# Decay rows of mLSTM and SSM spread by transfers through a DRAM scratch in place of one-hot matmuls

## The chip, the cores and the metric

The kernel runs on one core of one Trainium2 chip. The time is what the device takes for one execution, in microseconds (us). A core has a matmul engine (TensorE, PE in the profile), VectorE (DVE), ScalarE (ACT), GpSimd (POOL) and SyncE (SP), each with an instruction stream of its own; they meet through semaphores. Transfers are issued from an engine's stream and run on 16 DMA engines.

## The reference

Two layers of a decoder trunk on 256 tokens of width 1024. Each layer projects its input, runs four token mixers side by side (mLSTM, SSM, dilated attention, GLA; four heads each), projects back, normalises, and then runs a mixture of 64 experts with one shared expert. The change touches the decay of the first two mixers:

```python
def step(carry, inp):                       # mLSTM, one chunk
    C, n, m = carry
    qc, kc, vc, lic, lfc = inp
    b = jnp.cumsum(lfc, -1)
    log_d = jnp.where(causal, b[..., :, None] - b[..., None, :] + lic[..., None, :], -jnp.inf)
    log_inter = b + m[..., None]
    m_t = jnp.maximum(log_inter, log_d.max(-1))
    w_inter = jnp.exp(log_inter - m_t)
    s = jnp.einsum('bhtd,bhsd->bhts', qc, kc) * jnp.exp(log_d - m_t[..., None])
...
acs = jnp.cumsum(a, axis=2)                 # SSM
seg = jnp.where(causal[:, :, None, None], acs[:, :, :, None] - acs[:, :, None, :], -jnp.inf)
cb = jnp.einsum('bclgn,bcsgn->bclsg', Cc, Bc)
y_diag = jnp.einsum('bclsgr,bcsgrp->bclgrp', cb[..., None] * jnp.exp(seg), xc)
...
for l in range(DEPTH):
    y = token_mixer(x, w_in[l], ...)
    x = layer_norm(ALPHA * x + y, ln1_g[l], ln1_b[l])
    y = moe(x, router_w[l], ...)
    x = layer_norm(ALPHA * x + y, ln2_g[l], ln2_b[l])
```

Both mixers multiply a score map by an exponential of a difference: one term depends on the row, the other on the column of the map.

## The kernel before

Every engine has its program written out by hand, layer by layer, and waits on named semaphores. A score map has the key positions on the partitions and the query positions along the row; since it is causal only 384 of 512 columns are kept. The term of the key is one number per partition (the columns in RC and nac), and ScalarE adds it as the bias of its exponential. The term of the query is a row of 256 numbers that all 128 partitions need. VectorE builds these rows for all heads at once, four partitions of MR for mLSTM and partitions 64 to 67 of R for SSM, and gives rows_ready.

`head_row` (lines 523 to 528) spreads one row: a matmul whose weights hold ones in the row of one head and zeros in the others, with the four rows as the moving operand, leaves the head's row on all partitions of a PSUM bank, and counts in bc_done. `decay_arg` (lines 1356 to 1364) on VectorE waits for it, adds or subtracts it to the causal mask in two pieces into one of two buffers E, and gives bc_read and arg_ready. ScalarE takes the exponential (`decay`, lines 1046 to 1050), and VectorE multiplies it onto the scores (`ml_prob`, `ssm_prob`).

TensorE's order is the loop over 14 units of the combined input projection (lines 742 and 746), numbered u; unit u is copied out of PSUM by ScalarE (`unit`, line 1034), which also frees one of two banks. The table `BETWEEN` puts the mixers' matmuls between the units: the mLSTM scores of two heads and their two rows after units 5 and 6, the SSM score maps, two SSM rows and the mLSTM application (lines 514 to 516) after unit 12, the other two SSM rows after unit 13. Then follow the attention product (lines 756 and 759), which needs the copy of unit 13, the GLA and SSM applications, and the output projection (line 787).

SP loads the weights of unit group after unit group into the two halves of stage, and beside them early pieces of the expert weights. With group 2 it loads two parts of the norm weights, spread over the partitions, into rowp: columns 0 to 2047 for the norm after the mixers, and the small ones behind. In layer 1 the first part waits for x2_ready, since VectorE still reads the old weights there.

```python
def head_row(bank, rows, h):
    r = slice(rows.start, rows.start + H)
    src = MR if rows.start == 0 else R
    pe.matmul(bank[:, 0:T], cst[r, CST["head"]][:, h * P:(h + 1) * P], src[r, :],
              start=True, stop=True).then_inc(bc_done, 1)
```

## Time and profile before

| | us |
|---|---|
| median of 3 runs | 1407.16 |
| range of the runs | 1404.0 to 1408.4 |
| the profiled execution, its own time | 1405.24 |
| its span, first to last instruction | 1403.0 |
| TensorE busy | 1372.9 (98%) |
| VectorE busy | 606.4 (43%) |
| ScalarE busy | 288.6 (21%) |

Times in the rows are counted from the start of the span. Layer 0 has its mixers from 0 to 160 us and its expert loop from 196 to 690; layer 1 follows in the same order. A row of the timeline gives the start, the time to the end of the last of its merged instructions, the engine, the line, the operation, what is written and read, the shape, the number of instructions, and in brackets the idle time of that engine just before it and who ended it. Successive rows overlap, because matmuls are pipelined. On SP's rows the duration is that of the issue; how long a transfer takes to land is shown with the transfers.

### The profile page before, as it was taken

Reading aid. Unit: us, or ns where it says so; the run is one execution under the profiler, and the core shown is the slowest. Engines: PE = TensorE matmul, PEld = TensorE weight load, DVE = VectorE, ACT = ScalarE, POOL = GpSimd, SP = SyncE. Lnnn points to the kernel's source line nnn. Section 1 sums busy time; section 2 is a strip of 40 time slices with the busy share of each in tenths; the row PEclk is TensorE's granted clock in tenths of the full one; section 3 lists DMA queues with packets and bytes.
Section 4 is the critical chain, followed back from the end, with each engine's and each line's share of the span. In section 5 each row is a group of like instructions: output and inputs, shape, how many; then the busy total and the mean of one; then the engine's idle time right before and its main releaser. Section 6 shows DMA issues by size and latency. Waiting matters only on the chain.

```text
span 1403.0 us, 20290 instructions
## 1 busy us (share of the span) xinstructions
PE 1372.9 (98%) x7317; PEld 720.9 (51%) x7318; DVE 606.4 (43%) x1383; ACT 288.6 (21%) x556; POOL 0.2 (0%) x4
## 2 busy tenths in 40 slices
PE   8999999999999999999999999999999999999995
PEld 7646544455444444554476455455444444554442
DVE  2455653334333433334454557334333433343335
ACT  3233211111111111111242332111111111111111
POOL 0000000000000000000000000000000000000000
PEclk9999999999999999999999999999999999999998
DMA  6733749999999999999455327699999999999991
GB/s 238 277 120 121 307 155 371 402 402 401 403 393 402 400 400 401 401 404 402 182 206 227 121 109 270 235 383 404 397 397 403 399 398 403 398 403 403 395 393 52
DMA packets 94996, 455.25 MB, mean 324 GB/s; under 512 B 6128, under 2 KB 6512, under 8 KB 75376
## 3 DMA queue, kind: packets, MB, share of 16 engines
q1 hardware_dynamic: 94960, 454.76, 82.3%
q8 instruction: 23, 0.38, 0.1%
q14 instruction: 13, 0.11, 0.0%
HBM read 453.69 MB, written 1.05 MB: 324 GB/s over the span
## 4 chain that ended last, share of the span: by engine, by line
PE 94%; DVE 3%; ACT 1%; DMA 1%; issue 1%; SPq 0%; DVEq 0%
PE ps L924 31%; PE ps L864 13%; PE ps L961 9%; PE psA L961 8%; PE psA L881 7%; PE ps L746 6%; PE ps L742 4%; PE psA L787 4%; PE ps L881 2%; PE psA L808 2%; PE psA L941 2%; PE ps L706 2%; DMA stage<-in_w_in 1%; PE psA L889 1%; PE psA L816 1%
## 5 line engine op out<-in xcount | busy, mean ns | idle before, releaser
L924 PE MATMUL ps<-wbuf,misc 128*64 128x512 f32 x2048 | 450.4, 592 | 0.0
L924 PEld LDWEIGHTS ps<-wbuf,misc 128*64 128x64 f32 x2048 | 147.2, 137 | 292.5 <-issue 292.5
L1709 DVE SCALAR_TENSOR_TENSOR misc<-misc,ps 128x256 f32<-128x256 f32 x64 | 30.8, 481 | 385.8 <-ACT misc L1203 385.8
L864 PEld LDWEIGHTS ps<-misc,stage 128*128 128x128 bf16 x1632 | 168.8, 145 | 35.5 <-issue 34.6
L864 PE MATMUL ps<-misc,stage 128*128 128x256 bf16 (+1 forms) x1632 | 183.1, 269 | 0.1
L1249 DVE TENSOR_TENSOR ACC<-ACC,psA 128x512 f32<-128x512 f32 x192 | 125.7, 682 | 5.2 <-PE psA L881 3.2
L961 PE MATMUL ps<-wbuf,misc 128*64 128x512 f32 x512 | 124.0, 605 | 0.0
L961 PE MATMUL psA<-wbuf,misc 128*64 128x512 f32 x512 | 120.7, 592 | 0.0
L881 PE MATMUL psA<-Y,SelT 128*128 128x512 f32 x384 | 116.0, 410 | 0.0
L746 PE MATMUL ps<-stage,XT 128*128 128x512 f32 x256 | 114.5, 602 | 0.0
L1203 ACT ACTIVATE misc<-ps 128x256 f32<-128x256 f32 x64 | 24.6, 385 | 410.9 <-PE ps L924 410.9
L1673 DVE COPY misc<-ps 128x512 f32<-128x512 f32 x64 | 44.2, 691 | 115.2 <-PE ps L864 115.2
L881 PEld LDWEIGHTS psA<-Y,SelT 128*128 128x128 f32 x384 | 67.4, 189 | 39.1 <-issue 27.6
L991 ACT ACTIVATE Y<-ps 128x512 fp32r<-128x512 f32 x64 | 38.2, 597 | 200.9 <-PE ps L961 200.9
L746 PEld LDWEIGHTS ps<-stage,XT 128*128 128x128 f32 x256 | 48.2, 193 | 56.6 <-issue 55.6
L961 PEld LDWEIGHTS psA<-wbuf,misc 128*64 128x64 f32 x512 | 36.8, 137 | 73.0 <-issue 73.0
L1249 DVE TENSOR_TENSOR Y<-psA,Y 128x512 fp32r<-128x512 f32 x64 | 44.2, 691 | 61.7 <-ACT Y L991 61.7
L1249 DVE TENSOR_TENSOR Y<-ps,Y 128x512 fp32r<-128x512 f32 x64 | 44.2, 691 | 52.4 <-ACT Y L991 52.4
L991 ACT ACTIVATE misc<-ps 128x512 f32<-128x512 f32 x64 | 38.3, 599 | 100.4 <-PE ps L864 100.4
L742 PE MATMUL ps<-XT,stage 128*128 128x256 f32 x256 | 57.2, 382 | 0.0
L787 PE MATMUL psA<-stage,XT 128*128 128x512 f32 x128 | 56.4, 593 | 0.0
L742 PEld LDWEIGHTS ps<-XT,stage 128*128 128x128 f32 x256 | 48.0, 190 | 8.2 <-issue 2.0
(275 smaller groups left out, 1038.2 us busy)
## 6 DMA issues: line engine op xcount, KB each, us to landing
wbuf<-in_exp_w_gate SPq DMA_DIRECT2D x128, 1024.0 KB, 10.5
wbuf<-in_exp_w_up SPq DMA_DIRECT2D x128, 1024.0 KB, 15.9
wbuf<-in_exp_w_down SPq DMA_DIRECT2D x64, 2048.0 KB, 13.7
stage<-in_w_in SPq DMA_DIRECT2D x12, 2048.0 KB, 7.7
stage<-in_w_out SPq DMA_DIRECT2D x8, 1024.0 KB, 6.7
rowp<-in_rows SPq DMA_DIRECT2D x4, 1024.0 KB, 6.6
stage<-in_w_in SPq DMA_DIRECT2D x2, 1024.0 KB, 4.8
wbuf<-in_sh_w_gate SPq DMA_DIRECT2D x2, 1024.0 KB, 4.8
```

Of the source, the lines that this page charges most:

```text
L706: mm = pe.matmul(ps[u][:, m * T + t * P:m * T + (t + 1) * P], w[:, k, m * P:(m + 1) * P], XT3[:, k, t * P:(t + 1) * P], start=(k == 0), st ...
L742: mm = pe.matmul(bank[:, m * T:(m + 1) * T], w[:, k, c:c + P], XT3[:, k, :], start=(k == 0), stop=(k == KD - 1))
L746: mm = pe.matmul(bank, XT3[:, k, h * P:(h + 1) * P], w[:, k, :], start=(k == 0), stop=(k == KD - 1))
L787: mm = pe.matmul(ps[4 + 2 * t + n], XT3[:, k, t * P:(t + 1) * P], wo[:, k, n * 512:(n + 1) * 512], start=(i == 0 and k == 2 * m), stop=(i ...
L864: mm = pe.matmul(ps[1 + at // 512][:, at % 512:at % 512 + n], xs[i // NT][:, i % NT, k, :], Sel[:, i % NT, e0:e0 + es, :], start=(i == 0), ...
L881: mm = pe.matmul(ps[SCATTER_BANK[q]], SelT[1 - b][:, t * P:(t + 1) * P], Y2[:, i, n * 512:(n + 1) * 512], start=(i == 0), stop=(i == 1))
L924: mm = pe.matmul(ps[0][64 * e:64 * e + CAP, :], XG[:, k, CAP * (2 * b + e):CAP * (2 * b + e + 1)], wgu[b][:, e, :, k, :], start=(k == 0), ...
L961: mm = pe.matmul(ps[3 + n][64 * e:64 * e + CAP, :], HT[:, k, CAP * e:CAP * (e + 1)], wdn[b][:, e, k, n * 512:(n + 1) * 512], start=(k == 0 ...
L991: return act.activation(o, i, ACT.Copy)
L1249: return dve.tensor_tensor(o, a, b, op)
L1673: dve.tensor_copy(XG[:, k, CAP * e.start:CAP * e.stop], ps[2].rearrange("p (k s) -> p k s", k=k.stop - k.start)).then_inc(S.xg_dve, 1)
L1709: dve.scalar_tensor_tensor(Hh, HS, gslot, ps[0][:, F:2 * F], ALU.mult, ALU.mult)\
```

## The change

The four rows of each mixer no longer go through TensorE. ScalarE stores MR's four rows and R's four rows to a DRAM scratch, `decay_rows`, waits until both have landed, and loads each back with the same 4 KB read by all 128 partitions. They land in columns 0 to 1023 and 1024 to 2047 of rowp, which the norm weights of the first norm held before; these are now loaded later, after VectorE has read all eight rows, under a semaphore of their own. VectorE's `decay_arg` reads the rows from there. `head_row`, its eight calls per layer and their waits go; the transposes of `ssm_columns`, which waited for the first four rows to be read, wait for gla_logs.

```diff
         def C(name):
             return cst[:, CST[name]]
 
+        spread = [rowp[:, H * T * i:H * T * (i + 1)].rearrange("p (h t) -> p h t", h=H) for i in range(2)]
...
+        rows_out = nc.dram_tensor("decay_rows", (layers, 2, H, T), F32, kind="Internal").ap()
+        bc_loaded = [msem(f"bc_loaded{i}") for i in range(2)]
...
                         sp.wait_ge(proj_done, sum(UNITS[:gi - 1]))
                         load_in(l, gi)
                     if gi == 2:
-                        if l:
-                            sp.wait_ge(x2_ready, NT * l)
-                        sp.dma_start(rowp[:, 0:NORMS], rows_in[l][0:NORMS].partition_broadcast(P)).then_inc(rows_loaded, 16)
                         sp.dma_start(rowp[:, NORMS:], rows_in[l][2 * NORMS:ROWS].partition_broadcast(P))\
                           .then_inc(rows_loaded, 16)
                     if gi in (4, 5):
...
                     sp.wait_ge(proj_done, sum(UNITS[:len(UNITS) - 1 + b]))
                     sp.dma_start(wo[:, 2 * m:2 * m + 2, :], w_out[l][256 * m:256 * m + 256]
                                  .rearrange("(k p) d -> p k d", p=P)).then_inc(wo_loaded[m], 16)
+                sp.wait_ge(bc_read, 2 * H)
+                sp.dma_start(rowp[:, 0:NORMS], rows_in[l][0:NORMS].partition_broadcast(P)).then_inc(norm1_loaded, 16)
                 sp.wait_ge(mixers_done, 1)
                 sp.dma_start(sh_w[:, 0], sh_gate[l].rearrange("(p k) f -> p k f", k=KD)).then_inc(shared_loaded, 16)
                 sp.dma_start(sh_w[:, 1], sh_up[l].rearrange("(p k) f -> p k f", k=KD)).then_inc(shared_loaded, 16)
...
                 for _ in range(n):
                     pe.matmul(ps[1], weights, moving, start=True, stop=True)
 
-            def head_row(bank, rows, h):
-
-                r = slice(rows.start, rows.start + H)
-                src = MR if rows.start == 0 else R
-                pe.matmul(bank[:, 0:T], cst[r, CST["head"]][:, h * P:(h + 1) * P], src[r, :],
-                          start=True, stop=True).then_inc(bc_done, 1)
-
             def gla_gate_rows():
 
                 pe.wait_ge(gate_rows, 1)
...
                     pe.wait_ge(cst_loaded, 16)
                 else:
                     pe.wait_ge(score_read, max(h - 1, 0))
-                    pe.wait_ge(bc_read, max(h - 1, 0))
                 r = head_rows(h)
                 return mqkT[r, 2 + h // 2, :], mqkT[r, h // 2, :]
 
...
                 for h, k, q in heads2:
                     pe.matmul(ps[4 + h % 2][:, T:T + P], k[:, P:T], q[:, P:T],
                               start=True, stop=True).then_inc(score_done, 1)
-                for h, k, q in heads2:
-                    head_row(ps[2 + h % 2], slice(0, H), h)
 
             def rotated_columns():
 
...
             def ssm_columns():
 
                 pe.wait_ge(conv_ready, 1)
-                pe.wait_ge(bc_read, H)
+                pe.wait_ge(gla_logs, 1)
                 for t in range(NT):
                     for c in range(2):
                         mm = pe.transpose(ps[2][:, t * 256 + c * P:t * 256 + (c + 1) * P],
...
                     mm = pe.matmul(bank[:, T:T + P], k[:, P:T], q[:, P:T], start=True, stop=True)
                 mm.then_inc(score_done, 1)
 
-            def ssm_decay(h):
-                if h >= 2:
-                    pe.wait_ge(bc_read, H + h - 1)
-                head_row(ps[4 + h % 2], slice(64, 64 + H), h)
-
             def ml_apply():
                 pe.wait_ge(proj_read, FIRST["mlstm_vo"] + 2)
                 pe.wait_ge(sx_ready, 1)
...
                 9: [lambda: at_transposes(0), lambda: at_scores(2), lambda: at_transposes(1)],
                 10: [lambda: at_transposes(2), ssm_columns, lambda: at_transposes(3)],
                 11: [gla_scores],
-                12: [ssm_maps, lambda: ssm_decay(0), lambda: ssm_decay(1), ml_apply],
-                13: [lambda: ssm_decay(2), lambda: ssm_decay(3)],
+                12: [ssm_maps, ml_apply],
             }
 
             for l in range(layers):
...
                 link(act.activation(gdec, ps[2][:, 0:T], ACT.Identity, bias=colp[:, COL["gla_b"]]))
                 log1p_exp(gl, gdec)
                 act.sem_inc(gla_logs, 1)
+                act.wait_ge(rows_ready, 1)
+                for i, rows in enumerate((MR[0:H, :], R[64:64 + H, :])):
+                    act.dma_start(rows_out[l][i], rows).then_inc(rows_written, 16)
                 unit(FIRST["gla_qk"], (gqkT, both))
                 act.wait_ge(cols_done, 1)
                 link(act.activation(enm, ps[3].rearrange("p (t c) -> p t c", c=P)[:, 0:NT, 32:32 + H], ACT.Exp, scale=-1.0))
                 act.sem_inc(cols_ready, 1)
+                act.wait_ge(rows_written, 32)
+                if l:
+                    act.wait_ge(x2_ready, NT * l)
+                for i in range(2):
+                    act.dma_start(rowp[:, H * T * i:H * T * (i + 1)], rows_out[l][i].rearrange("h t -> (h t)")
+                                  .partition_broadcast(P)).then_inc(bc_loaded[i], 16)
                 for t in range(NT):
                     unit(FIRST["att_qk"] + t, (aqk[:, t].rearrange("p h s e -> p (h s e)"), both))
 
...
                 link(dve.tensor_scalar(nac, RC[:, :, 64:64 + H], -1.0, None, ALU.mult))
                 dve.sem_inc(cols_ready, 1)
 
-                def decay_arg(n, bank, sign):
-
-                    dve.wait_ge(bc_done, n + 1)
+                def decay_arg(n, sign):
+
+                    i, h = n // H, n % H
+                    dve.wait_ge(bc_loaded[i], 16)
                     e = E[n % 2]
                     cm = C("causal")
-                    link(tt(e[:, 0:T], cm[:, 0:T], bank[:, 0:T], sign))
-                    link(tt(e[:, T:SCORE], cm[:, T:SCORE], bank[:, P:T], sign))
+                    link(tt(e[:, 0:T], cm[:, 0:T], spread[i][:, h, :], sign))
+                    link(tt(e[:, T:SCORE], cm[:, T:SCORE], spread[i][:, h, P:T], sign))
                     dve.sem_inc(bc_read, 1)
                     dve.sem_inc(arg_ready, 1)
 
                 def ml_arg(h):
-                    decay_arg(h, ps[2 + h % 2], ALU.subtract)
+                    decay_arg(h, ALU.subtract)
 
                 def ml_prob(h):
                     dve.wait_ge(exp_ready, h + 1)
...
                     dve.sem_inc(prob_ready, 1)
 
                 def ssm_arg(h):
-                    decay_arg(H + h, ps[4 + h % 2], ALU.add)
+                    decay_arg(H + h, ALU.add)
 
                 def ssm_prob(h):
                     dve.wait_ge(exp_ready, H + h + 1)
...
                 def row(name):
                     return row_of(name).unsqueeze(1).broadcast_to([P, NT, 256])
 
-                dve.wait_ge(rows_loaded, 32)
+                dve.wait_ge(rows_loaded, 16)
                 dve.tensor_copy(before16, before)
                 link(dve.tensor_copy(ones16, ones[:, 0:P]))
                 yml, ysm, ygl = (ACCv[:, :, 256 * i:256 * (i + 1)] for i in (0, 1, 3))
...
                 link(mul(ysm, ysm, st3[:, :, 0:1].broadcast_to([P, NT, 256])))
                 dve.sem_inc(y_ready, 1)
 
+                dve.wait_ge(norm1_loaded, 16)
                 for t in range(NT):
                     for n in range(2):
                         dve.wait_ge(op_done, 2 * t + n + 1)
```

TensorE at the mLSTM scores, after unit 5. Before (L557 and L559 are the scores, L527 the rows, L742 the next unit):

```order
L557 MATMUL psA<-wbuf 128x256 [waits score_read,cst_loaded,bc_read,cols_ready,proj_read]
L557 MATMUL psA<-wbuf 128x256
L559 MATMUL psA<-wbuf 128x128 x2
L527 MATMUL ps2<-misc,cst 128x256
L527 MATMUL ps3<-misc,cst 128x256
L742 MATMUL ps0<-XT,stage 128x256 [waits proj_read,in_loaded0]
L742 MATMUL ps0<-XT,stage 128x256 x15
L557 MATMUL psA<-wbuf 128x256 [waits score_read,bc_read]
```

The same place now (L553, L555 and L730):

```order
L553 MATMUL psA<-wbuf 128x256 [waits cst_loaded,score_read,cols_ready,proj_read]
L553 MATMUL psA<-wbuf 128x256
L555 MATMUL psA<-wbuf 128x128 x2
L730 MATMUL ps0<-XT,stage 128x256 [waits proj_read,in_loaded0]
L730 MATMUL ps0<-XT,stage 128x256 x15
L553 MATMUL psA<-wbuf 128x256 [waits score_read]
```

The two rows are gone, and the next unit follows the scores.

TensorE behind unit 13, the last of the projection. Before (L746 the unit, L527 the last two SSM rows, L756 and L759 the attention product):

```order
L746 MATMUL ps1<-stage,XT 128x512 [waits proj_read]
L746 MATMUL ps1<-stage,XT 128x512 x7
L527 MATMUL psA<-misc,cst 128x256 [waits bc_read] x2
L756 MATMUL ps1<-wbuf 64x256 [waits at_trc,proj_read]
L756 MATMUL ps1<-wbuf 64x256
L759 MATMUL ps1<-wbuf 64x128 x2
```

The same place now (L734, L744 and L747):

```order
L734 MATMUL ps1<-stage,XT 128x512 [waits proj_read]
L734 MATMUL ps1<-stage,XT 128x512 x7
L744 MATMUL ps1<-wbuf 64x256 [waits at_trc,proj_read]
L744 MATMUL ps1<-wbuf 64x256
L747 MATMUL ps1<-wbuf 64x128 x2
```

The attention product, which waits for the copy of this unit (proj_read), now stands right behind it.

ScalarE from the last GLA logarithm to the copies of the attention projection. Before (L1028 the logarithm, L991 the copies, L1081 the exponential of the mLSTM columns):

```order
L1028 ACTIVATE wbuf<-wbuf 128x256 [waits act_own]
L991 ACTIVATE wbuf<-ps1 128x512 [waits act_own,proj_done]
L1081 ACT_TABLE_LOAD
L1081 ACTIVATE misc<-ps3 128x8 [waits cols_done]
L991 ACTIVATE wbuf<-ps0 128x512 [waits act_own,proj_done]
```

The same place now (L1016, L979 and L1072; L1069 and L1078 are the new transfers):

```order
L1016 ACTIVATE wbuf<-wbuf 128x256 [waits act_own]
L1069 DMA decay_rows<-misc 4x256 [waits act_own,rows_ready]
L1069 DMA decay_rows<-misc 4x256
L979 ACTIVATE wbuf<-ps1 128x512 [waits proj_done]
L1072 ACT_TABLE_LOAD
L1072 ACTIVATE misc<-ps3 128x8 [waits cols_done]
L1078 DMA rowp<-decay_rows 128x1024 [waits act_own,rows_written]
L1078 DMA rowp<-decay_rows 128x1024
L979 ACTIVATE wbuf<-ps0 128x512 [waits proj_done]
```

The stores stand behind the logarithm, the loads behind the exponential and a wait for the stores.

## Rows read from the trace of the kernel before

**Rows 1.** The page: the chain that ended last, by engine

```profile
PE 94%; DVE 3%; ACT 1%; DMA 1%; issue 1%; SPq 0%; DVEq 0%
```

**Rows 2.** Windows: busy us (instructions) per engine, PE clock, DMA share, GB/s

```profile
195.00:690.00 495.00, 494.52 (x2731) 243.98 (x2731) 187.41 (x391) 80.19 (x157) 0.00 (x0) 1.00 0.96 382
```

**Rows 3.** Line 527: ns min/median/max, first and last start in us

```profile
L527 PE MATMUL ps<-misc,cst x16: 374/374/479, 54.1 to 753.6; 4*128 4x256 f32 x16
```

**Rows 4.** Timeline of TensorE, mixers of layer 0

```profile
54.12 1.13 PE L527 MATMUL ps<-misc,cst 4*128 4x256 f32 x4
55.17 7.17 PE L742 MATMUL ps<-XT,stage 128*128 128x256 f32 x32
62.28 0.70 PE L557 MATMUL psA<-wbuf 64*128 64x256 f32 x4
...
115.22 1.13 PE L527 MATMUL psA<-misc,cst 4*128 4x256 f32 x4
116.27 0.44 PE L514 MATMUL ps<-wbuf,misc 128*128 128x65 f32 x2
...
119.00 7.08 PE L746 MATMUL ps<-stage,XT 128*128 128x512 f32 x16
126.02 1.13 PE L527 MATMUL psA<-misc,cst 4*128 4x256 f32 x4
127.07 0.65 PE L756 MATMUL ps<-wbuf 128*64 128x256 f32 x4
...
131.25 0.39 PE L514 MATMUL ps<-wbuf 128*128 128x64 f32 x2
```

**Rows 5.** Timeline of ScalarE, mixers of layer 0

```profile
39.41 0.60 ACT L991 ACTIVATE wbuf<-ps 128x512 f32<-128x512 f32 x1 [4.00 <-PE ps L742]
...
46.50 0.60 ACT L991 ACTIVATE wbuf<-ps 128x512 f32<-128x512 f32 x1 [5.00 <-PE ps L746]
53.37 0.60 ACT L991 ACTIVATE wbuf<-ps 128x512 f32<-128x512 f32 x1 [6.27 <-PE ps L746]
...
126.12 0.66 ACT L991 ACTIVATE wbuf<-ps 128x256 f32<-128x256 f32 x2 [7.45 <-PE ps L746]
```

**Rows 6.** Timeline of VectorE, mixers of layer 0

```profile
54.95 0.75 DVE L1249 TENSOR_TENSOR misc<-cst,ps 128x256 f32<-128x256 f32 x2 [12.16 <-PE ps L527]
...
60.58 0.56 DVE L1372 SCALAR_TENSOR_TENSOR misc<-psA,misc 128x384 f32<-128x384 f32 x1 [0.32 <-DVE misc L1372]
...
115.95 0.75 DVE L1249 TENSOR_TENSOR misc<-cst,psA 128x256 f32<-128x256 f32 x2 [3.67 <-PE psA L527]
...
129.67 0.56 DVE L1249 TENSOR_TENSOR wbuf<-psA,misc 128x384 f32<-128x384 f32 x1 [0.22 <-ACT misc L1050]
```

**Rows 7.** Timeline of SP: the issues of two expert loads, layer 0

```profile
39.95 0.39 SPq L410 DMA_DIRECT2D wbuf<-in_exp_w_gate  x1
40.38 1.86 SPq L412 DMA_DIRECT2D wbuf<-in_exp_w_up  x1
```

**Rows 8.** Transfers of the whole span: KB each, median us to landing

```profile
ln_cols<-in_rows SPq DMA_DIRECT2D x1, 8.0 KB, 6.3
```

**Rows 9.** Transfers issued from 38 to 45 us, the same columns

```profile
stage<-in_w_in SPq DMA_DIRECT2D x1, 2048.0 KB, 8.3
wbuf<-in_exp_w_gate SPq DMA_DIRECT2D x1, 1024.0 KB, 10.5
wbuf<-in_exp_w_up SPq DMA_DIRECT2D x1, 1024.0 KB, 12.5
```

**Rows 10.** Tile rowp: its reader at the residual norm, and its loads' landing

```profile
L1278 DVE SCALAR_TENSOR_TENSOR X<-X,lnb,rowp x4: 1284/1284/1285, 158.2 to 856.5; 128x1024 f32<-128x1024 f32 x4
...
DMA to landing us min/median/max: 5.8/7.2/7.8
```

**Rows 11.** Timeline of TensorE, layer 1: the last projection unit

```profile
808.78 8.78 PE L746 MATMUL ps<-stage,XT 128*128 128x512 f32 x16
```

**Rows 12.** Windows, as rows 2: layer 1 at the start of that unit

```profile
809.00:812.00 3.00, 3.00 (x4) 1.24 (x5) 2.45 (x11) 0.00 (x0) 0.00 (x0) 0.50 0.00 0
```

More of the change, by code:

```diff
@@ L300, in hybrid_kernel @@
         rows_loaded = msem("rows_loaded")
+        norm1_loaded = msem("norm1_loaded")
         wo_loaded = [msem(f"wo_loaded{m}") for m in range(4)]
@@ L325, in hybrid_kernel @@
         score_read = msem("score_read")
-        bc_done = msem("bc_done")
+        rows_written = msem("rows_written")
+        rows_out = nc.dram_tensor("decay_rows", (layers, 2, H, T), F32, kind="Internal").ap()
+        bc_loaded = [msem(f"bc_loaded{i}") for i in range(2)]
         bc_read = msem("bc_read")
```

## The prediction

> **What bounds the kernel now.** I read the page's chain first, then the two stages, then each engine around the removed matmuls. The chain that ended last is TensorE for 94% of the span [rows 1]. In the expert loop of layer 0 TensorE is busy 494.5 of 495 us while the transfers take 0.96 of the 16 engines [rows 2]. TensorE releases those loads, so they move with it: a layer that enters its expert loop earlier leaves it earlier. So what counts is how much earlier TensorE gets through the mixers, twice. There it runs almost back to back too, and a one-hot spread stands in its stream as work of its own.
>
> **What the change removes.** Each head_row call is a matmul with 4 rows of weights, run in two passes: line 527 counts 16 instructions into ps over both layers, 374 ns each at the median [rows 3]; the SSM rows are written in the same way into psA. The instructions overlap, so their duration isn't the price; the price is the step from the first of a pair to whatever TensorE starts next. For the first mLSTM pair that is 54.12 to 55.17, or 1.05 us; for the first SSM pair 115.22 to 116.27, 1.05 us; for the last pair 126.02 to 127.07, 1.05 us [rows 4]. The second mLSTM pair has the same four instructions and I give it 1.05 us.
>
> Which of these four come back?
>
> Pairs one and two stand between projection units whose inputs are there long before: the copies that free the banks end at 46.50 + 0.60 and 53.37 + 0.60 [rows 5]. All of it comes back: 2 x 1.05 = 2.10 us. The second scores (62.28) then want to start at 61.23. They need the second mLSTM product, which ended at 60.58 + 0.56 = 61.14 with arguments begun at 54.95 [rows 6]. Arguments from memory can begin once the last attention projection is copied, 53.37 + 0.60 = 53.97, so the product ends some 0.9 us earlier and the scores don't wait. Vector instructions keep their durations in this sum; the 0.9 us cover a source that is a little slower.
>
> Pair three comes back as well, 1.05 us: what follows it (the mLSTM application at 116.27) waits for nothing late, and VectorE's SSM arguments, which had to wait for this pair, need it no longer.
>
> Pair four is different. Behind it stands the attention product, which needs ScalarE's copy of the last projection unit. That copy starts at 126.12, 0.10 after the start of the fourth pair, and takes 0.66 us [rows 5], so it ends at 126.78; with some 0.1 us of signalling TensorE starts at about 126.9 instead of 127.07. The matmuls covered a wait of 0.87 us that now lies open: 0.18 us come back, not 1.05.
>
> Behind that, the SSM rows (131.25) need the last SSM product, which ended at 129.67 + 0.56 = 130.23 [rows 4, 6]. Its chain starts from the mLSTM application and moves with it, so it stays ahead by about 1 us.
>
> Sum per layer: 2.10 + 1.05 + 0.18 = 3.33 us; two layers 6.7 us.
>
> **What it adds.** ScalarE gets two stores of 4 KB after its last GLA logarithm and two 1 MB broadcasts after line 1081. At these places it idled 4.00 us ahead of 39.41, from 35.4 on, and 5.00 us ahead of 46.50, from 41.5 on [rows 5]. SP's issues next to them took 0.39 us, one of them 1.86 us [rows 7]; a pair on ScalarE is 0.8 to 3.7 us, inside either idle stretch. Nothing is charged. Queued behind a ScalarE that waited for the stores would be the attention copies, which TensorE needs only at 54.1.
>
> The stores leave at about 36. For a few KB the nearest row is the 8 KB load, 6.3 us behind other traffic [rows 8]: landing by 42.3 at worst, against 41.5 when ScalarE asks. So the broadcasts leave between 41.5 and 42.3, then meet 4 MB from SP. A gate load issued at 39.95 landed after 10.5 us and the up load behind it, issued at 40.38, after 12.5 us, at 52.9 [rows 7, 9]: 1 MB costs 52.88 - 50.45 = 2.4 us of the full rate. Lower bound of the first broadcast: 42 plus the 5.8 us of the quickest load of weight rows, a broadcast of the same kind [rows 10], 47.8. Upper bound, all of SP's 4 MB first: 52.9 + 2.4 = 55.3. I take about 50, near the lower end, since those row loads had another load in front of them too. TensorE begins to wait at 54.95, where arguments began before; the upper bound costs 0.4 us a layer. The second broadcast holds the SSM rows, which nothing needs before 115.95 - 3.67 = 112.3, when VectorE began to wait for the third pair [rows 6].
>
> Here the Trainium skill bears on the sum. Its page "DMA: Bandwidth & Descriptors", section "Issuing engines are not separate DMA queues", says that transfers started by different engines run on the same 16 DMA engines and interleave. By that, ScalarE's queue would share with SP's rather than follow it, and the sum would stay at 6.7; by strict order it would be 6.7 - 0.8 = 5.9. No row before has two such queues.
>
> The conv weights, issued ahead of 39.95, land after 8.3 us [rows 9], near 47.8. With both broadcasts ahead of them they land 4.8 us later, at 52.6, still before 54.1. The early load of the first norm rows (1 MB, ahead of all this) goes; it moves behind the output weights, after the last SSM argument, and so ahead of the product at 129.67 [rows 6]. Its first reader is the residual norm at 158.2 [rows 10], so it has over 20 us. SP waits there for eight argument signals, and behind it are only the shared and expert loads that wait for the mixers' end. In layer 1 SP loses a wait for x2_ready and ScalarE gains it; VectorE gives that signal ahead of rows_ready in its own order, for which ScalarE has waited by then, so it costs nothing.
>
> **The sum.** The profiled execution took 1405.24 us for a span of 1403.0; this lies 1.9 us under the median of the three, 1407.16. Against its own time the forecast is 1405.24 - 6.7 = 1398.5; against the median 1400.5. I say 1400, for the clock below is a little more likely to help than to hurt.
>
> **Rivals.**
> *The clock moves.* In layer 1 the unit behind the mLSTM application took 8.78 us, in layer 0 7.08 [rows 4, 11]; the granted clock there was 0.50, the lower of the two levels of 1.2 and 2.4 GHz, for 809 to 812 [rows 12]. Ahead of it TensorE ran narrow matmuls, the third pair among them. One such stretch costs 1.7 us. With that pair gone the stretch ahead is shorter and may keep the clock: 1400.5 - 1.7 = 1398.8, with a second one saved elsewhere 1397.1. But the bare wait of 0.87 us per layer ahead of the next narrow stretch may cost it: plus 1.7 in each layer gives 1400.5 + 3.4 = 1403.9. The page "TensorE: Matmul & The Clock Gate" of the Trainium skill (section "What's actually happening") says that the throttled state is the default and activity releases it, which speaks against putting a wait where matmuls were. I give the loss 0.1 and a gain 0.2, inside the main case.
>
> *The gain is given back in part.* The broadcasts land at 55 to 57, or the stores disturb the load of the attention weights that is under way with them. At 1 to 2 us a layer this gives 1400.5 + 2 to 4, some 1403.5. For it: SP's 4 MB keep the transfers occupied until 52.9 [rows 7, 9]. Against it: the bounds above. 0.14.
>
> *Slower: the rows come late.* One source row read 128 times from memory just written may run below the full rate. From 54.95 on, each microsecond of landing costs TensorE one at the second scores, in both layers; at 54.95 + 3.33 = 58.3 the gain is gone. If a broadcast takes four times its 2.4 us, and that behind SP's traffic, the first lands at 52.9 + 9.7 = 62.6, a loss of 4.3 us a layer: 1407.2 + 8.6 = 1415.8. Against it: the loads of weight rows, broadcasts too, landed 5.8 to 7.8 us after their issue [rows 10]. 0.07.
>
> *It does nothing.* If these matmuls filled time in which TensorE would wait anyway, as the fourth does, the time stays at 1407. The third pair would need a late VectorE product for that; the rows show VectorE waiting for TensorE instead (12.16 us at 54.95) [rows 6]. 0.04.
>
> **How the numbers follow.** The forecast with its clock gains has 0.65, the clock's loss 0.1, the partial gain 0.14, slower 0.07, nothing 0.04. From 1396 (two clock stretches saved and a microsecond of scatter) to 1405 (the partial case) holds a little over 8 in 10. About 0.3%, or 4.2 us, is what a measurement can tell here, so "faster" ends at 1402.9. The main case lies below it but for a tenth of it; of the clock's loss and of the partial gain a third each. That gives faster 0.67, within 0.3% 0.25, slower 0.08.
>
> **What would show it.** Right: no line 527 left; the second conv unit and all after it earlier by 1.05, 2.1 and 3.2 us in turn; an open wait of about 0.9 us on TensorE for ScalarE ahead of the attention product; VectorE's first mLSTM arguments released by ScalarE's copy near 54, not by a transfer; its SSM arguments starting right after the GLA maps; the norm rows landed long before the residual. Wrong: a transfer as releaser of the arguments, a wait of TensorE ahead of the second scores, a later conv or attention load, or stretches of half clock in places where there were none.

## The result, and the profile after

The changed kernel takes 1395.11 us, the median of 6 runs (1393.17 to 1397.65), against 1404.44 for 6 runs of the kernel before (1402.02 to 1408.4): a ratio of 0.993, 95% interval 0.9911 to 0.995. Forecast were 1400, between 1396 and 1405. The direction held; the time lies 0.9 us below the range. The profiled execution took 1395.0 us for a span of 1393.1, 9.9 less than the span before.

The page: the chain, and the queue of ScalarE's transfers, which is new.

```profile
q10 hardware_dynamic: 608, 2.11, 0.4%
...
PE 93%; DVE 3%; DMA 1%; ACT 1%; issue 1%; SPq 0%; DVEq 0%
```

The chain is TensorE's as before [rows 1]. So TensorE's stream is to be compared. Its timeline in the mixers of layer 0, the answer to [rows 4]:

```profile
53.77 0.39 PE L555 MATMUL psA<-wbuf 64*128 64x128 f32 x4
54.09 7.17 PE L730 MATMUL ps<-XT,stage 128*128 128x256 f32 x32
61.20 0.70 PE L553 MATMUL psA<-wbuf 64*128 64x256 f32 x4
...
115.82 7.08 PE L734 MATMUL ps<-stage,XT 128*128 128x512 f32 x16
123.65 0.65 PE L744 MATMUL ps<-wbuf 128*64 128x256 f32 x4 [0.75 <-ACT wbuf L979]
...
130.51 3.65 PE L775 MATMUL psA<-stage,XT 128*128 128x512 f32 x8
```

The scores at 53.77 are followed by the projection at once, and the second scores (61.20, before 62.28) show no wait. Unit 13 starts at 115.82 instead of 119.00, the attention product at 123.65 instead of 127.07, behind an open wait of 0.75 us for ScalarE. That is 1.08, 3.18 and 3.42 us earlier, as the prediction had it in turn (1.05, 3.15, 3.33). VectorE shows the other side, the answer to [rows 6]:

```profile
54.04 0.76 DVE L1246 TENSOR_TENSOR misc<-cst,rowp 128x256 f32<-128x256 f32 x2 [11.27 <-ACT wbuf L979]
...
110.31 0.76 DVE L1246 TENSOR_TENSOR misc<-cst,rowp 128x256 f32<-128x256 f32 x2 [0.15 <-DVE wbuf L1498]
```

The mLSTM arguments are released by ScalarE's copy and not by a transfer, and the SSM arguments begin right behind VectorE's own copy at 110.31 instead of waiting for TensorE until 115.95. ScalarE's timeline, with its four DMA issues, and the transfers issued from 38 to 45 us, the answers to [rows 5] and [rows 9]:

```profile
35.50 0.82 ACTq L1069 DMA_DIRECT2D decay_rows<-misc  x2
39.39 0.60 ACT L979 ACTIVATE wbuf<-ps 128x512 f32<-128x512 f32 x1 [4.00 <-PE ps L730]
...
41.59 0.91 ACTq L1078 DMA_DIRECT2D rowp<-decay_rows  x2
...
122.94 0.66 ACT L979 ACTIVATE wbuf<-ps 128x256 f32<-128x256 f32 x2 [8.57 <-PE ps L734]
...
stage<-in_w_in SPq DMA_DIRECT2D x1, 2048.0 KB, 8.4
wbuf<-in_exp_w_gate SPq DMA_DIRECT2D x1, 1024.0 KB, 13.3
wbuf<-in_exp_w_up SPq DMA_DIRECT2D x1, 1024.0 KB, 15.4
rowp<-decay_rows ACTq DMA_DIRECT2D x2, 512.0 KB, 9.7
```

The issues lie in ScalarE's idle time. The broadcasts are 512 KB each, and 9.7 us is the median of the two: the first, with the mLSTM rows, lands 8.6 us after its issue at 41.59, at 50.2, the second near 53. SP's two expert loads beside them land 2.8 and 2.9 us later than before (13.3 and 15.4 against 10.5 and 12.5); those are far from needed. The norm rows, now issued at 125.4, bring no wait at their first reader, at 154.8.

Layer 1 brings more than layer 0. The last projection unit, the answer to [rows 11], and the shared expert's product behind the routing, whose row before reads `876.87 7.11 PE L816`:

```profile
802.36 7.08 PE L734 MATMUL ps<-stage,XT 128*128 128x512 f32 x16
...
868.53 5.42 PE L804 MATMUL psA<-stage 128*128 128x512 f32 x12 [0.69 <-ACT stage L979]
```

Two stretches in which the granted clock stood at 0.50, the lower level, are gone: 8.78 to 7.08 us and 7.11 to 5.42, so 3.39 us. The rest of the 9.9 is 6.5 us, near the 6.7 that was worked out from the removed matmuls. The experiments ask whether these stretches were chance.

### The profile page after: what moved, and what is told of

Its sections match the earlier page's. It is cut to its first block, busy times and chain, and to the rows that moved or that the text cites. A ratio compares the mean times of both kernels' runs of the same rounds, so it can differ in the third digit from the quotient of the medians.

```text
span 1393.1 us, 20239 instructions
## 1 busy us (share of the span) xinstructions
PE 1361.3 (98%) x7286; PEld 713.7 (51%) x7286; DVE 606.7 (44%) x1383; ACT 287.8 (21%) x556; POOL 0.2 (0%) x4
## 4 chain that ended last, share of the span: by engine, by line
PE 93%; DVE 3%; DMA 1%; ACT 1%; issue 1%; SPq 0%; DVEq 0%
PE ps L912 32%; PE ps L852 13%; PE ps L949 9%; PE psA L949 8%; PE psA L869 7%; PE ps L734 6%; PE psA L775 4%; PE ps L730 4%; PE ps L869 2%; PE psA L796 2%; PE psA L929 2%; PE ps L694 2%; DMA stage<-in_w_in 1%; PE psA L877 1%; PE ps L820 1%
## 5 line engine op out<-in xcount | busy, mean ns | idle before, releaser
L734 PE MATMUL ps<-stage,XT 128*128 128x512 f32 x256 | 112.8, 595 | 0.1
L979 ACT ACTIVATE Y<-ps 128x512 fp32r<-128x512 f32 x64 | 38.2, 597 | 200.9 <-PE ps L949 200.9
L734 PEld LDWEIGHTS ps<-stage,XT 128*128 128x128 f32 x256 | 47.5, 190 | 55.8 <-issue 54.5
L979 ACT ACTIVATE misc<-ps 128x512 f32<-128x512 f32 x64 | 38.3, 599 | 98.4 <-PE ps L852 98.4
L730 PE MATMUL ps<-XT,stage 128*128 128x256 f32 x256 | 57.2, 381 | 0.0
L979 ACT ACTIVATE Y<-psA 128x512 fp32r<-128x512 f32 x64 | 38.2, 597 | 67.9 <-PE psA L949 67.9
## 6 DMA issues: line engine op xcount, KB each, us to landing
wbuf<-in_exp_w_gate SPq DMA_DIRECT2D x128, 1024.0 KB, 10.5
```

The source lines that it names most:

```text
L730: mm = pe.matmul(bank[:, m * T:(m + 1) * T], w[:, k, c:c + P], XT3[:, k, :], start=(k == 0), stop=(k == KD - 1))
L734: mm = pe.matmul(bank, XT3[:, k, h * P:(h + 1) * P], w[:, k, :], start=(k == 0), stop=(k == KD - 1))
L979: return act.activation(o, i, ACT.Copy)
```

## Experiments

One yardstick runs through all of them. Each run lists its span and the mean granted clock of TensorE. Span times clock is called the full-clock part here, the rest of the span the lost part; means over a kernel's runs, since the clock is given to 0.001 (1.4 us of a single run). The kernel before, in 137 runs beside these experiments, has a median of 1405.4, a full-clock part of 1392.9 and a lost part of 10.2 (standard error 0.2). The changed kernel in 12 runs has 1386.3 and 7.1 (0.4). So the change takes 6.6 us from the first and 3.1 from the second, and 0.3 lie outside the span (2.2 us before, 1.9 after).

Not all of the lost part costs time. Behind TensorE's last matmul every profile has a tail of some 14.4 us, in which VectorE finishes the last norm and the output is stored. In the profile before (busy us of TensorE, weight load, VectorE, ScalarE and GpSimd after the length, then the granted clock, the share of the DMA engines and GB/s):

```profile
1388.60:1403.00 14.40, 0.00 (x0) 0.00 (x0) 10.33 (x16) 0.41 (x2) 0.00 (x0) 0.63 0.18 73
```

That is 5.3 us of lost part in which TensorE has nothing to do; over all profiles it is 5.0 to 6.6. Only what lies ahead of the tail costs time, and there it comes in stretches of 1.7 us: three in the profile before, five in that of before_again, one in each of the two of the changed kernel. With tails of 5.3 and 5.4 before and 5.6 after, the split of 6.6 and 3.1 can be off by 0.3.

The runs come from several chips: before_again, ssm_only, ml_only and the first pair3_back from one, after_again, the first pair3_wide, pair4_back and gla_first from another, before_wide3, before_wide12 and rows_late from a third, before_wide_all from a fourth, four_back and four_wide from a fifth, before_no3 and the two repeats from a sixth. The kernel before beside them lost 9.7, 11.1, 9.5, 10.2, 11.1 and 10.3 in turn, with standard errors of 0.4 to 0.9. So a difference of 1 us between chips says little.

| run | median us (runs) | full-clock part | lost part ± standard error |
|---|---|---|---|
| before_again | 1405.23 (12) | 1393.1 | 9.9 ± 0.8 |
| after_again | 1395.62 (6) | 1386.7 | 7.0 (all at clock 0.995) |
| ml_only | 1400.04 (12) | 1388.8 | 10.0 ± 0.7 |
| ssm_only | 1401.01 (12) | 1390.5 | 8.8 ± 0.5 |
| pair3_back, again | 1400.16 (11), 1400.29 (9) | 1387.5 | 10.8 ± 0.4 |
| pair3_wide, again | 1397.24 (6), 1398.29 (6) | 1387.9 | 8.0 ± 0.35 |
| pair4_back | 1395.91 (6) | 1387.1 | 7.0 ± 0.4 |
| four_back | 1404.73 (12) | 1393.2 | 9.4 ± 0.8 |
| four_wide | 1402.1 (12) | 1390.9 | 9.2 ± 0.6 |
| before_no3 | 1400.56 (9) | 1390.9 | 7.9 ± 0.5 |
| before_wide3 | 1403.02 (11) | 1392.9 | 8.2 ± 0.5 |
| before_wide12 | 1401.66 (12) | 1392.1 | 7.9 ± 0.7 |
| before_wide_all | 1402.13 (12) | 1391.3 | 8.4 ± 0.4 |
| rows_late | 1396.45 (5) | 1386.2 | 8.1 ± 0.5 |
| gla_first | 1393.33 (6) | 1384.4 | 7.2 ± 0.4 |

### Is it the removed matmuls, pair by pair?

Theory 1: the change gives TensorE's 6.7 us and the rest is scatter of the clock. Theory 2: the third pair, with its 4 rows ahead of the mLSTM application, helps to bring the clock down, and its removal gives back more than its own time.

The kernel before beside itself:

> The kernel before, once more, to see how its time is spread over executions and where its clock falls. Theory 1 (the change gives TensorE's time alone, 6.7 us; what is over is the clock's scatter, the same in both kernels): executions from 1402 to 1408 us in steps of about 1.7 us, one step per stretch of half clock, and as many stretches on average as the changed kernel has. Theory 2 (the third pair of one-hot matmuls, right ahead of the mLSTM application, helps to lower the clock, and its removal gives 1.7 us wherever that no longer happens): the same times, but on average one or two stretches more than the changed kernel, and in the profile one of them behind the mLSTM application in at least one layer.

It took 0.9998 of it (0.9983 to 1.0013). Its profile has unit 13 of layer 0 at the lower clock, where [rows 4] had 7.08 us:

```profile
119.30 8.59 PE L746 MATMUL ps<-stage,XT 128*128 128x512 f32 x16
```

So this stretch comes and goes between executions of one kernel, and what a single profile says of it is no measure.

The changed kernel with the third pair put back, its result unread (`head_row` is back without its signal):

```diff
+            def dummy_pair():
+                for h in (0, 1):
+                    head_row(ps[4 + h], slice(64, 64 + H), h)
...
-                12: [ssm_maps, ml_apply],
+                12: [ssm_maps, dummy_pair, ml_apply],
```

> The changed kernel with two one-hot matmuls per layer put back between the SSM maps and the mLSTM application, into banks that nobody reads; VectorE does not wait for them. Theory 1: plus 2 x 1.05 us of TensorE, 1397.2 us against 1395.1, with no more half-clock stretches than the changed kernel. Theory 2: plus 2.1 us and one or two stretches of 1.7 us, 1399 to 1400 us, with half clock in the unit behind the mLSTM application.

1400.16, or 5.05 us over the changed kernel, for two matmul pairs of 1.05 us. In the means of these 11 runs the full-clock part is 1.4 us larger (1387.7) and the lost part 3.3 (10.4). Theory 1 alone doesn't make 5.

Each half of the change alone: the mLSTM rows by matmul and the SSM rows by transfer (ssm_only), and the other way round (ml_only). In ssm_only the core of it is

```diff
-                for i, rows in enumerate((MR[0:H, :], R[64:64 + H, :])):
+                for i, rows in ((1, R[64:64 + H, :]),):
...
+                for h, k, q in heads2:
+                    head_row(ps[2 + h % 2], slice(0, H), h)
```

> Only the SSM rows go through the scratch; the mLSTM rows are spread by matmuls as before. Gone are the third and the fourth pair, worth 1.05 + 0.3 us a layer by the traces. Theory 1: 1404.4 - 2.7 = 1401.7 us. Theory 2: the clock's part comes with the third pair, so 1399 us. On TensorE a wait of 0.75 us per layer ahead of the attention product, as in the changed kernel.

> Only the mLSTM rows go through the scratch; the SSM rows are spread by matmuls as before. Gone are the first and the second pair, 2.1 us a layer. Theory 1: 1404.4 - 4.2 = 1400.2 us. Theory 2: the same 1400.2 us, since the third pair stays, with the clock falling behind the mLSTM application as often as before.

In the full-clock part, ssm_only lies 2.4 under the kernel before (predicted for pairs three and four: 2 x 1.23 = 2.5) and ml_only 4.1 (predicted for pairs one and two: 4.2). The terms of the sum hold one by one. In the lost part ml_only, which keeps the third pair, has 10.0, and ssm_only, which doesn't, 8.8, against 9.7 for the kernel before on this chip. That is the direction of theory 2, but less than it asked for: ssm_only took 1401.01 us where theory 1 had 1401.7 and theory 2 had 1399.

### The third pair: its rows or its time?

Two matmuls of 128 rows in the same place:

```diff
+            def wide_pair():
+                for h in (0, 1):
+                    pe.matmul(ps[4 + h][:, 0:T], ident, convout[:, 0, :], start=True, stop=True)
```

> In the place between the SSM's maps and the application of mLSTM, two matmuls of 128 rows (identity against 128x256 of the convolution's output) stand instead of the two one-hot matmuls of 4 rows that gave 1400.16 there; their result is not read. Both kinds cost 1.05 us at full clock. If what counts is that the weights and the data had only 4 rows, this gives 1395.1 + 2.1 = 1397.2 and a lost part near that of the changed kernel. If what counts is only the 1.05 us of time or the later start of what follows, it gives 1400, as the one-hot pair did. If the 5 us of the one-hot pair were scatter, both come out alike too, near 1397.2 to 1398.5.

> The changed kernel as it is, beside the variants of this call. Both theories: 1395.1 us, 0.993 of the kernel before. The part of the span that mean granted clock leaves out (span times one minus the clock) was 7.2 us a run in the changed kernel, 9.7 in the one before and 10.4 with two one-hot matmuls put back. If that difference is real (the clock theory), this run again has about 7; if it was scatter, it lies near 9.

The changed kernel came out at 1395.62 and the 128-row pair at 1397.24: 1.6 us, within the 2.1 us of a full-clock price. Both were then repeated with the 4-row pair beside the 128-row pair on one chip, with a third kernel, the one before without its third pair:

```diff
-                head_row(ps[4 + h % 2], slice(64, 64 + H), h)
+                if h < 2:
+                    pe.sem_inc(bc_done, 1)
+                else:
+                    head_row(ps[4 + h % 2], slice(64, 64 + H), h)
```

> Repeat of the changed kernel with two 128-row matmuls in the third pair's place, which gave 1397.24 with a lost part of 7.4 (6 runs), now on the same chip as the 4-row pair. Rows count in this place: again 1397.2 and a lost part of 7.4, some 3 us under the 4-row pair. Rows don't count (as with all eight matmuls at 128 rows, which lost 9.2): both near 1399 with a lost part of 9.

> Repeat of the changed kernel with the third pair put back at 4 rows, which gave 1400.16 with a lost part of 10.4 (11 runs). Rows count in this place: again 1400.2, with a half-clock stretch behind the pair in the profile. Rows don't count: near 1399, as the 128-row pair.

> The kernel before without its third pair (the first two SSM heads' rows are not spread and their decay is made from other numbers); all else stands. At full clock the pair costs 1.05 us a layer: full-clock part 1393.0 - 2.1 = 1390.9. If the third pair is needed for the half-clock stretch behind it (unit 13 of the projection), the lost part falls from 10 to 7 or 8 and no such stretch is in the profile: 1400 to 1401. If the lost part hangs on all the removed work together, it stays at 9 to 10: 1402 to 1403.

The 4-row pair loses 10.8 us to the clock (20 runs), the 128-row pair 8.0 (12 runs), at nearly the same full-clock part (1387.5 and 1387.9). On the chip that ran both it is 11.2 ± 0.6 against 8.6 ± 0.6. Without the third pair the kernel before loses 7.9 where the unchanged one beside it loses 10.3, and its full-clock part is 1390.9, just as written down. Windows of two microseconds in layer 1, in the columns of the tail above, at the mLSTM application and the start of the unit behind it, first pair3_back_again with 4 rows, then pair3_wide_again with 128:

```profile
804.00:806.00 2.00, 2.00 (x18) 2.00 (x17) 0.00 (x0) 0.00 (x0) 0.00 (x0) 0.86 0.00 0
806.00:808.00 2.00, 2.00 (x5) 1.16 (x5) 1.20 (x6) 0.00 (x0) 0.00 (x0) 0.50 0.00 0
```

```profile
804.00:806.00 2.00, 2.00 (x17) 1.81 (x17) 0.20 (x2) 0.00 (x0) 0.00 (x0) 1.00 0.00 0
806.00:808.00 2.00, 2.00 (x6) 0.95 (x5) 1.73 (x9) 0.00 (x0) 0.00 (x0) 1.00 0.00 0
```

TensorE is busy without a gap in both; only the one with the 4-row pair ahead falls to half. Counted over all profiles, a stretch of half clock at the start of unit 13, in one layer or both, stands in five of the seven that have the 4-row third pair (before, before_again, pair3_back, pair3_back_again, four_back; not in ml_only and before_wide12), and in none of the twelve others. A second stretch, behind the routing (182 to 191 or 871 to 884 us), is not tied to the rows: pair3_wide, pair3_wide_again, before_wide3 and before_no3 have it too. The changed kernel has it in neither of its two profiles, nor have pair4_back, gla_first, rows_late and ssm_only. What brings it stays open. The two kinds of pair also differ in the numbers that they multiply; that was not varied alone.

### The kernel before with 128 rows

```diff
-                pe.matmul(bank[:, 0:T], cst[r, CST["head"]][:, h * P:(h + 1) * P], src[r, :],
-                          start=True, stop=True).then_inc(bc_done, 1)
+                weights, moving = cst[r, CST["head"]][:, h * P:(h + 1) * P], src[r, :]
+                if src is R and h < 2:
+                    weights, moving = ident, convout[:, 0, :]
+                pe.matmul(bank[:, 0:T], weights, moving, start=True, stop=True).then_inc(bc_done, 1)
```

That is before_wide3; before_wide12 takes `src is MR` and `mqkT[:, 0, :]`, before_wide_all all four pairs.

> The kernel before with one thing changed: the third pair of each layer (first SSM pair, ahead of the mLSTM application) multiplies 128 rows (identity by the convolution's output, 128x256) in place of 4; number, place and order of the instructions stay, the decay of two SSM heads comes out as other numbers. The kernel before spends 1393.0 us of its span at full clock and loses 10.0 us to the lower clock, on the mean of 45 runs. Clock theory (the 4 rows there bring on the half-clock stretches): full-clock part unchanged at 1393, lost part down to 7 to 7.5, 1402.0 to 1402.5. Rival (what counts is how full of work the stretch is, or the phase of what follows, not the rows): as before, 1404.7 to 1407.

> The kernel before with pairs one and two of each layer (mLSTM, behind the scores) at 128 rows (identity by the query projection) in place of 4; the decay of the mLSTM comes out as other numbers. If only the third pair brings on the half-clock stretches, nothing changes: 1404.7 to 1407, lost part 10. If every 4-row pair in a run of narrow matmuls does its share (the variant that kept these two pairs alone lost 8.75, against 7.1 in the changed kernel), the lost part falls by 1.5, 1403 to 1404.

> The kernel before with all eight one-hot matmuls of a layer at 128 rows (identity by the query projection, or by the convolution's output) in place of 4; number, place and order stay, the decays come out as other numbers. With one pair or two of four made wide the lost part came to about 8 in place of 9.5 to 10, and every variant without a 4-row pair in a run of narrow matmuls lost about 7.1. If the rows are the whole cause, this one loses 7.1 as well, with a full-clock part of 1392 to 1393: 1401 to 1402. If the lost part depends on the removal itself (the work that follows starts 1.05 to 3.3 us earlier in a layer) or on chance, it stays at 8 to 10: 1403 to 1405.

They lose 8.2, 7.9 and 8.4 where the kernel before beside them lost 9.5, 9.5 and 10.2, each difference about twice its standard error. For the third pair that agrees, though it is not quite the 7 to 7.5 expected. That pairs one and two do as much with the third still at 4 rows, and that all four do no more, does not fit a theory in which the third pair alone counts. As a check that nothing else in the change has a price, the changed kernel got all four pairs back, unread, at 4 rows and at 128:

> The changed kernel (rows by transfer, as it is) with all eight one-hot matmuls of a layer put back in their old places, 4 rows each, results unread. If the whole change of time comes from these matmuls and the transfers cost and give nothing, the kernel before is there again: full-clock part 1386.4 + 6.7 = 1393.1, lost part 9.9, 1405. If the transfers or VectorE's reads from SBUF have a share of their own, the full-clock part differs from 1393 by it.

> The same with 128 rows (identity by the query projection or the convolution's output) in each of the eight, results unread. Rows as the whole cause of the clock's part: full-clock part 1393.1, lost part 7.1, 1402.2, against 1405 with 4 rows. Rows as a share only, as the kernel before with 128 rows had it (8.4): 1403.4. If the rows do not count, both come out at 1405 with the same lost part.

four_back is the kernel before again: 1404.73, full-clock part 1393.2 where 1393.1 was expected. The transfers and VectorE's reads from memory cost and give nothing. But four_wide loses as much as four_back (9.2 and 9.4), against the theory, and is faster for another reason: a full-clock part 2.3 us smaller. Timelines of TensorE, four_back and then four_wide:

```profile
54.21 1.13 PE L531 MATMUL ps<-misc,cst 4*128 4x256 f32 x4
55.27 7.17 PE L744 MATMUL ps<-XT,stage 128*128 128x256 f32 x32
62.37 0.70 PE L560 MATMUL psA<-wbuf 64*128 64x256 f32 x4
```

```profile
54.23 1.13 PE L531 MATMUL ps<-wbuf,cst 128*128 128x256 f32 x4
55.19 7.07 PE L744 MATMUL ps<-XT,stage 128*128 128x256 f32 x32
62.19 0.70 PE L560 MATMUL psA<-wbuf 64*128 64x256 f32 x4
```

From the pair to the next scores it is 8.16 us with 4 rows and 7.96 with 128: 0.1 us less for the pair and 0.1 for the unit behind it. Eight pairs make 1.6 of the 2.3 us. The tail bears on the rest, first four_back, then four_wide:

```profile
1387.57:1402.00 14.43, 0.00 (x0) 0.00 (x0) 10.33 (x16) 0.41 (x2) 0.00 (x0) 0.65 0.18 73
1383.98:1398.40 14.42, 0.00 (x0) 0.00 (x0) 10.33 (x16) 0.41 (x2) 0.00 (x0) 0.55 0.18 73
```

The clock fell earlier in four_wide's tail: 6.5 us of its lost part lie there and cost nothing, against 5.1 of four_back's. Ahead of the tail four_wide has one stretch of half clock, four_back two. before_wide_all has 6.4 in its tail and no stretch ahead of it. So the lost parts of these two kernels understate what the 128 rows gave. That is one profiled execution each; how the tails of the other runs lie is not known.

### The fourth pair, and the gap that it leaves

> Two one-hot matmuls put back behind projection unit 13, where the changed kernel's TensorE stands idle for 0.75 us for ScalarE's copy; their result is not read. By the step of the prediction (1.05 us in a gap of 0.75 to 0.87): 0.2 to 0.3 us a layer, so 1395.5 to 1395.8. If the clock theory holds for any 4-row pair wherever it stands, up to 2.5 us more, 1398. If the gap is not free (its cause moves with the work), 2.1 us, 1397.2.

1395.91, 0.3 us over the changed kernel beside it, and the lost part stays at 7.0. Two 4-row matmuls in this place bring no stretch of lower clock. Its timeline has the pair where the wait was:

```profile
121.70 1.13 PE L531 MATMUL psA<-misc,cst 4*128 4x256 f32 x4
122.76 0.65 PE L756 MATMUL ps<-wbuf 128*64 128x256 f32 x4
```

Useful work can stand there instead. gla_first puts the application of GLA ahead of the attention product:

```diff
+                pe.wait_ge(proj_read, 13)
+                rows_of(ps[0], PT, gv)
                 pe.wait_ge(proj_read, 14)
...
                 mm.then_inc(at_out, 1)
-                rows_of(ps[0], PT, gv)
```

On ScalarE the sigmoid and its signal move ahead of the copy of the attention output.

> Fills the 0.75 us gap behind projection unit 13 with useful work: the application of GLA is put ahead of the attention product that waits for ScalarE's copy, and ScalarE's sigmoid ahead of its copy of the attention output. Nothing is left out. If the gap is on the path, 0.75 us a layer: 1393.6. If the work behind it (ScalarE's copy of the attention output, the group norm of GLA) ends later by as much and the output projection waits for it, no change, 1395.1, and slower by up to 1 us a layer if that copy becomes the last to end.

```profile
115.25 7.08 PE L734 MATMUL ps<-stage,XT 128*128 128x512 f32 x16
124.89 0.65 PE L746 MATMUL ps<-wbuf 128*64 128x256 f32 x4
...
129.22 2.36 PE L776 MATMUL psA<-stage,XT 128*128 128x512 f32 x5
```

No wait is left, and from unit 13 to the output projection it is 13.97 us where the changed kernel takes 14.69 (115.82 to 130.51): 0.72 us a layer. 1393.33 is the fastest of all, 0.9908 of the kernel before (0.9887 to 0.9929) and 2.3 us under the changed kernel beside it, of which the timeline explains 1.4.

### Are the rows just in time?

ScalarE's two broadcasts are issued one projection unit later; their old place goes:

```diff
                 for t in range(NT):
                     unit(FIRST["att_qk"] + t, (aqk[:, t].rearrange("p h s e -> p (h s e)"), both))
+                    if t == 0:
+                        act.wait_ge(rows_written, 32)
+                        if l:
+                            act.wait_ge(x2_ready, NT * l)
+                        for i in range(2):
+                            act.dma_start(rowp[:, H * T * i:H * T * (i + 1)], rows_out[l][i].rearrange("h t -> (h t)")
+                                          .partition_broadcast(P)).then_inc(bc_loaded[i], 16)
```

> The changed kernel with ScalarE's two broadcasts issued one projection unit later, at 47.1 us in place of 41.6. Nothing is left out. With the 9.7 us that they take to land, they are there at 56.8 to 58.3, and VectorE, which starts its mLSTM arguments at 54.04 behind ScalarE's copy, would wait for them 3 to 4 us. The prediction's slower rival says that this costs nothing until a landing of 58.3, and a microsecond a layer for each one behind: 1395.1 to 1396. If the path starts at VectorE's own start, the second scores (61.2) wait for their buffers 1 to 2 us a layer: 1397 to 1399.5.

1396.45, with a full-clock part of 1386.2 against 1386.3: nothing that shows. ScalarE, VectorE and the transfers in its profile:

```profile
48.03 0.84 ACTq L1081 DMA_DIRECT2D rowp<-decay_rows  x2
54.89 0.60 ACT L979 ACTIVATE wbuf<-ps 128x512 f32<-128x512 f32 x1 [6.27 <-PE ps L734]
...
55.58 0.76 DVE L1247 TENSOR_TENSOR misc<-cst,rowp 128x256 f32<-128x256 f32 x2 [11.27 <-ACT wbuf L979]
...
rowp<-decay_rows ACTq DMA_DIRECT2D x2, 512.0 KB, 7.6
```

Issued later, the broadcasts took 7.6 us at the median instead of 9.7, with less of SP's traffic beside them. The first landed 7.1 us after 48.03, at 55.1, and VectorE, still released by ScalarE's copy, began at 55.58. So the delay used up the slack but for half a microsecond and made no wait; what a later landing costs was not tried.

## Why the prediction was right and where it was wrong

**TensorE's sum, 6.7 us: right.** The full-clock part fell by 6.6, within the 0.3 that the tail leaves open. The terms held singly: 4.2 for pairs one and two (4.1 measured with ml_only), 2.5 for pairs three and four (2.4 with ssm_only). The third pair alone gave 2.0 of its 2.1 when taken out of the kernel before (before_no3), but cost only 1.2 when put back into the changed kernel (pair3_back, 20 runs); why is open. The wait behind unit 13 is 0.75 us where 0.87 was worked out, so the fourth pair gave 0.24 us, not 0.18.

**What it adds, nothing: right.** four_back shows that the rows' way through memory has no price of its own. One number in this step was wrong: the broadcasts are 512 KB each, not 1 MB. The first broadcast landed at 50.2, inside the bounds of 47.8 and 55.3 and near the 50 taken, though that was worked out for twice the bytes. SP's two loads, issued 1.7 and 1.2 us ahead of it, landed behind it, at 53.2 and 55.8, and 2.8 and 2.9 us later than before. So the two queues share, as the Trainium skill's "DMA: Bandwidth & Descriptors" says under "Issuing engines are not separate DMA queues"; strict order would have put the landing behind SP's. The conv weights were not disturbed (8.4 us against 8.3).

**The clock: this is the step that failed.** The prediction saw the stretch, named the third pair, priced it at 1.7 us and a second at another 1.7, and then put all this into a side case of 0.2 with "I say 1400, for the clock below is a little more likely to help than to hurt". So the sum held 0.5 us for it (1400 in place of 1400.5), where the lost part fell by 3.1: it belonged there with its mean. Some 2.3 to 2.8 of that hang on the third pair (10.2 to 7.9 by taking it out of the kernel before, 10.8 to 8.0 by giving it 128 rows in the changed kernel), with a standard error of about 0.5 each. That it is the pair's 4 rows, and not its time, rests on the repeated comparison of 4 with 128 rows and on where the stretches stand in the profiles; two of seven profiles with that pair show none there, so a single execution can go either way. What the other pairs do is open: before_wide12 lost less with its third pair at 4 rows, and ssm_only lost 8.8 without one. The feared loss from the bare wait did not come: pair4_back and gla_first, which fill it, lose as little as the changed kernel, 7.0 and 7.2 against 7.1. So the rule of the Trainium skill's "TensorE: Matmul & The Clock Gate", section "What's actually happening" (the throttled state is the default, activity releases it), as the prediction used it, gave the wrong sign here: the stretch in which the clock fell had TensorE busy without a gap, and the one with an open wait of 0.75 us kept it at the higher level.

**The anchor.** The forecast was made against the median of three runs, 1407.16. Over 137 runs the kernel before has 1405.4; the profiled execution's 1405.24 was the better base, and the prediction had it. 1405.4 - 6.6 - 3.1 - 0.3 = 1395.4 is the time that came. The miss of 1400.5 - 1395.1 = 5.4 us is thus 1.8 of anchor, 3.1 of clock, 0.3 outside the span and 0.2 of scatter; the 0.5 that the forecast held for the clock comes off it. The rivals with late rows, with a gain given back and with no gain fell.

## What to carry to other kernels

Price a matmul that is taken from a full TensorE by the step to its successor, and look separately at what its place does to the granted clock; stretches of half clock that come and go between executions belong in the forecast with their mean, measured over many runs. Spreading a few rows over the partitions by a store and a broadcast load cost nothing here, where an idle engine issued it 12.4 us ahead of its reader, or 7.5 in rows_late. And where a removed matmul uncovers a wait, look for work behind the wait that does not need it: here that gave more (0.72 us a layer) than the removal of the fourth pair itself (0.24).

## What the runs showed of the hardware

- A stretch in which TensorE never idled fell to half clock in five of seven profiles where a 4-row pair stood ahead of it, and in none of five with a 128-row pair there; the lost part was 10.8 against 8.0 us in the changed kernel.
- The same 4-row pair in another place, behind a 128-row unit, brought no loss (7.0).
- At equal clock a 4-row pair costs 1.05 us to its successor and a 128-row pair 0.96, and the 128-row unit behind it 0.1 us more after 4 rows: fewer rows were not cheaper.
- The mean granted clock also counts stretches in which TensorE has no work: 5.0 to 6.6 us of each profiled execution's lost part stood behind its last matmul.
